# The first convolution and its gate move among the last feature groups, weight transfers are issued in four lots, and two batches take both convolutions first

## The diff under test

Five edits:

- **Order of PE.** Convolution 0 is made after feature group 3 of the last block, ahead of groups 4 to 7, and gate 0 after group 5. Convolutions 1 and the first half of 2 follow the last group, then gate 1, then the rest.
- **ACT.** The GeLU of each 128 features waits for its own group; the first runs ahead of gate 0, the other three behind it.
- **DVE.** Convolution 0 and the diagonals go among the last `fm_out`; convolution 2 stands behind the `gmul` of gate 0. In batches 2 and 5 both convolutions are taken ahead of the first and second `mul`, where one stood behind the first `mul` and the other behind the first scan.
- **POOL.** The 20 weight transfers are issued in four lots of 5, one behind each of casts 0 to 3.
- **Places.** The first convolution now takes banks 0 and 1, and `xc0` and `xc1` change places in memory. The pairs of banks follow a written table at the first four holders and the same turn of four after.

```diff
-CONVS_AFTER = {1: [3], 9: [8], 10: [9]}
-
-STEPS = [("conv", n_, half_) for n_ in range(3) for half_ in range(2)]
-for g_ in range(24):
+CONVS_AFTER = {0: [2], 1: [3], 9: [8], 10: [9]}
+
+STEPS = [("conv", 0, 0), ("conv", 0, 1), ("gate", 0, 0), ("gate", 0, 1), ("conv", 1, 0), ("conv", 1, 1), ("conv", 2, 0),
+         ("gate", 1, 0), ("gate", 1, 1), ("conv", 2, 1), ("conv", 3, 0), ("conv", 3, 1)]
+for g_ in range(2, 24):
...
+PAIR_OF = [0, 0, 2, 0] + [(2, 6, 4, 0)[k_ % 4] for k_ in range(len(HOLDERS) - 4)]
...
-            for i in range(20):
-                e.dma_start(out=wbf_d[i * 128:(i + 1) * 128, :], in_=wst_d[i * 128:(i + 1) * 128, :]).then_inc(d_cv[i], 16)
...
                     e.tensor_copy(out=xcb[n % 4].full(), in_=xc[n % 4].full()).then_inc(s_xcb, 1)
+                    if n < 4:
+                        to_bf16(5 * n, 5 * n + 5)
...
+            last = fm_before(7)
+            e.wait_ge(s_fme, last + 1)
+            e.wait_ge(s_pads, 4)
+            steps(0, 2)
+            fm_group(7, 4, last + 4)
+            qk_transpose(30)
+            fm_group(7, 5, last + 5)
+            e.wait_ge(d_wbd, 16)
+            steps(2, 4)
+            qk_transpose(31)
+            fm_group(7, 6, last + 6)
+            fm_group(7, 7, last + 7)
+            steps(4, len(STEPS))
...
-            part2(30)
-            part2(31)
-            gelu()
...
+            part2(30)
+            gelu(0)
+            gate(0, 0)
+            gate(0, 1)
+            part2(31)
+            for cc in range(1, 4):
+                gelu(cc)
...
                     first, second = CONVS_BESIDE_ROOTS.get(b + 1, (None, None))
-                    mul(g)
+                    if first and FIRST_GATES[b + 1] == 0:
+                        conv(first)
+                        mul(g)
+                        conv(second)
+                        first = second = None
+                    else:
+                        mul(g)
...
             conv(0)
+            fm_out(7, 4, fm_before(7) + 4)
+            fm_out(7, 5, fm_before(7) + 5)
             diagonals(1)
+            fm_out(7, 6, fm_before(7) + 6)
+            diagonals(2)
+            fm_out(7, 7, fm_before(7) + 7)
+            diagonals(3)
+            e.wait_ge(s_fme, 48)
             conv(1)
```

More of the change, by code:

```diff
@@ L97 @@
 assert sorted(s_[1] for s_ in HOLDERS if s_[0] == "conv") == list(range(16))
+PAIR_OF = [0, 0, 2, 0] + [(2, 6, 4, 0)[k_ % 4] for k_ in range(len(HOLDERS) - 4)]
+HOLDER_BEFORE = [max([j_ for j_ in range(k_) if PAIR_OF[j_] == PAIR_OF[k_]] + [-1]) for k_ in range(len(HOLDERS))]
 def late_units(tb):
@@ L301, in build_program @@
         LI.append(at_.take(f"li{i}", 1024, F32))
-    xc = [(B if i < 2 else C).take(f"xc{i}", 1024, F32) for i in range(4)]
+    xc = [(B if i < 2 else C).take(f"xc{i}", 1024, F32) for i in (1, 0, 2, 3)]
+    xc[0], xc[1] = xc[1], xc[0]
     LR = [C.take(f"lr{i}", 1024, F32) for i in range(3)]
@@ L347, in pair_of @@
     def pair_of(s):
-        return (4, 0, 2, 6)[HOLDER[s if s[0] == "gate" else s[:2] + (0,)] % 4]
+        return PAIR_OF[HOLDER[s if s[0] == "gate" else s[:2] + (0,)]]
     def PB(s):
@@ L561, in _, with to_bf16 @@
             e.dma_start(out=WP.full(), in_=w_proj[:, :]).then_inc(d_wp, 16)
-            for i in range(20):
-                e.dma_start(out=wbf_d[i * 128:(i + 1) * 128, :], in_=wst_d[i * 128:(i + 1) * 128, :]).then_inc(d_cv[i], 16)
+            def to_bf16(lo, hi):
+                for i in range(lo, hi):
+                    e.dma_start(out=wbf_d[i * 128:(i + 1) * 128, :], in_=wst_d[i * 128:(i + 1) * 128, :]).then_inc(d_cv[i], 16)
             for k, s in enumerate(STEPS):
@@ L759, in _ @@
                     ssq(blk + 1)
[L760 to L764, removed]
             def qk(n):
@@ L929, in gate, with pair_free @@
                 i_.then_inc(s_rp, 1)
[L931 to L952, removed]
+            def pair_free(k):
+                if HOLDER_BEFORE[k] >= 0:
+                    b = HOLDERS[HOLDER_BEFORE[k]]
                     if b[0] == "conv":
@@ L956, in _, with steps @@
                         e.wait_ge(s_ra, 2 * b[1] + b[2] + 1)
-                if s[0] == "conv":
-                    conv(s[1], s[2])
-                else:
-                    gate(s[1], s[2])
+                elif PAIR_OF[k] == 0:
+                    e.wait_ge(s_vx, 31)
+                    e.wait_ge(s_qn, 31)
+                elif PAIR_OF[k] == 2:
+                    e.wait_ge(s_vx, 32)
+                    e.wait_ge(s_qn, 32)
+                elif PAIR_OF[k] == 6:
+                    e.wait_ge(s_qke, 32)
+                    e.wait_ge(s_col, 8)
+                else:
+                    e.wait_ge(s_fme, 48)
+            def steps(lo, hi):
+                for s in STEPS[lo:hi]:
+                    if s in HOLDER:
+                        pair_free(HOLDER[s])
+                    if s[0] == "conv":
+                        conv(s[1], s[2])
+                    else:
+                        gate(s[1], s[2])
+            last = fm_before(7)
[11 more added lines that the diff above has]
+            steps(4, len(STEPS))
             e.wait_ge(s_ra, 48)
@@ L1062, in part2, with gelu @@
                 act(KT[blk].c(i * 128, (i + 1) * 128), PSB(7, 512, [[1, 128]]), AF.Copy).then_inc(s_qke, 1)
-            def gelu():
-                e.wait_ge(s_fme, 48)
+            def gelu(cc):
+                e.wait_ge(s_fme, fm_before(7) + 4 + cc + 1)
                 table("gelu")
-                for cc in range(4):
-                    act(GX[cc].full(), GX[cc].full(), AF.Gelu).then_inc(s_gelu, 1)
+                act(GX[cc].full(), GX[cc].full(), AF.Gelu).then_inc(s_gelu, 1)
             squares(0, 0)
@@ L1163, in _ @@
                     roots(g // ROOTS - 1)
-                if g != 1:
+                if g > 1:
                     gate(g, 0)
@@ L1434, in _ @@
                     diagonals(0)
-            for j in range(4, 8):
-                fm_out(7, j, fm_before(7) + j)
             def conv(n):
@@ L1512, in _ @@
             conv(0)
+            fm_out(7, 4, fm_before(7) + 4)
+            fm_out(7, 5, fm_before(7) + 5)
             diagonals(1)
+            fm_out(7, 6, fm_before(7) + 6)
+            diagonals(2)
+            fm_out(7, 7, fm_before(7) + 7)
+            diagonals(3)
+            e.wait_ge(s_fme, 48)
             conv(1)
-            diagonals(2)
-            diagonals(3)
-            conv(2)
             for g in range(24):
```

## What the kernel has to compute

```python
hn = rms_norm(h, mix_norm)
q, k, v, xr, xg = split(hn @ w_in)
q, k = axial_rope(rms_norm(q)), axial_rope(rms_norm(k))
y_attn = block_attention(q, k, v)                 # 4096 keys, 2048 own queries
xc = conv1d(xr, conv_w, width 4, pad (2, 1)) + conv_b     # depthwise
r, i = sigmoid(xc @ wa + ba), sigmoid(xc @ wx + bx)       # per direction, 8 blocks of 64
a = exp(8 * r * log_sigmoid(lam))
u = sqrt(1 - a*a) * (i * xc)
hr = scan_forward(a[0], u[0]) + scan_backward(a[1], u[1]) # h[t] = a[t] h[t-1] + u[t]
y = concat(rms_norm(y_attn), rms_norm(hr * gelu(xg)))
h = h + y @ w_out
h = h + square(relu(rms_norm(h) @ w_up)) @ w_down
h = h + sigmoid(rms_norm(h) @ w_ple_gate) * (p @ w_ple_proj)
out = rms_norm(h)
```

## Baseline

| | us |
|---|---|
| three runs of the kernel before | 1400.32, 1401.19, 1466.78 |
| median | 1401.19 |
| the profiled execution | 1402.51, span of its slowest core (core 6) 1401.0 |
| spans of the 8 cores | 1390.2 to 1401.0 |
| PE, ACT, DVE, POOL busy | 1226.5 (88%), 906.0 (65%), 615.1 (44%), 460.2 (33%) |
| chain that ended last, by engine | PE 72%, ACT 14%, issue 7%, DVE 5% |

### One profiled run, no edit

The page is one execution under the profiler, slowest core; times in us unless marked ns, Lnnn a source line. Parts: engine busy times, 40 slices in busy tenths (PEclk is TensorE's granted clock), DMA queues, the critical chain, the costliest instruction groups (busy, mean ns, idle before and its releaser), DMA issues.

```text
span 1401.0 us, 35725 instructions; the slowest of 8 cores (1390.2 to 1401.0 us)
## 1 busy us (share of the span) xinstructions
PE 1226.5 (88%) x13643; PEld 518.1 (37%) x13688; DVE 615.1 (44%) x870; ACT 906.0 (65%) x1127; POOL 460.2 (33%) x460
## 2 busy tenths in 40 slices
PE   3799997674477779999998999999889999999995
PEld 2455543231122223444433344443334434444442
DVE  2668976989922202322216343121624321364226
ACT  4565658798999997665676765667777677230014
POOL 1335582121021105432214743221464320246312
PEclk9999999797698999999999999999999999999998
DMA  9922129999910232223221253322124242354441
GB/s 177 226 58 57 16 31 119 107 109 117 106 32 1 65 147 69 92 97 117 93 92 62 72 173 126 125 92 92 62 70 152 92 153 92 121 154 184 150 151 60
DMA packets 25875, 144.03 MB, mean 103 GB/s; under 512 B 4976, under 2 KB 6128, under 8 KB 13424
## 3 DMA queue, kind: packets, MB, share of 16 engines
q1 hardware_dynamic: 20160, 110.29, 22.7%
q0 software_dynamic: 5552, 31.46, 17.8%
HBM read 164.81 MB, written 29.36 MB: 139 GB/s over the span
## 4 chain that ended last, share of the span: by engine, by line
PE 72%; ACT 14%; issue 7%; DVE 5%; DMA 1%; POOL 1%; ACTq 0%; DVEq 0%; POOLq 0%
PE ps L667 71%; ACT PT L989 7%; ACT la L989 2%; ACT lr L989 1%; ACT L996 1%; DMA xT<-xT 1%; DVE HF L1482 1%; DVE gz L1297 1%; DVE H L1297 1%; DVE xc L1294 0%; ACT sqx L989 0%; DVE gz L1291 0%; POOL xcb L574 0%; DVE yan L1297 0%; DVE fgh L1291 0%
## 5 line engine op out<-in xcount | busy, mean ns | idle before, releaser
L989 ACT ACTIVATE PT<-ps,misc 128x1024 bf16<-128x1024 f32 x512 | 536.6, 1125 | 194.7 <-PE ps L667 194.6
L667 PE MATMUL ps<-hb,ring 128*32 128x512 bf16 (+1 forms) x3646 | 230.7, 386 | 7.8 <-DVE gz L1291 7.1
L667 PE MATMUL ps<-AT,ring 128*32 128x512 bf16 (+1 forms) x3033 | 232.8, 379 | 0.5 <-issue 0.2
L667 PE MATMUL ps<-QT,KT 64*128 64x512 bf16 x1024 | 172.1, 392 | 63.8 <-ACT PT L989 59.1
L667 PE MATMUL ps<-PT,VX 128*32 128x512 bf16 x3072 | 219.2, 392 | 0.5
L480 POOL TENSOR_TENSOR AT<-rl 128x512 bf16<-128x512 f32 x128 | 138.3, 1082 | 181.9 <-DVE rl L1294 181.9
L1294 DVE TENSOR_SCALAR rl<-ps 128x512 f32<-128x512 f32 x128 | 88.3, 691 | 205.3 <-PE ps L667 200.9
L1291 DVE TENSOR_TENSOR gz<-ps,rr 128x512 f32<-128x512 f32 x64 | 44.2, 691 | 281.1 <-PE ps L667 278.7
L667 PEld LDWEIGHTS ps<-AT,ring 128*32 128x32 bf16 (+1 forms) x3040 | 106.5, 97 | 114.9 <-issue 1.7
L667 PEld LDWEIGHTS ps<-hb,ring 128*32 128x32 bf16 (+1 forms) x3648 | 103.8, 98 | 117.1 <-issue 18.6
L667 PEld LDWEIGHTS ps<-QT,KT 64*128 64x128 bf16 x1024 | 37.7, 94 | 196.0 <-issue 196.0
(11 more groups left out here) (137 smaller groups left out, 1428.5 us busy)
## 6 DMA issues: line engine op xcount, KB each, us to landing
ring<-wbf SPq DMA_DIRECT2D x80, 1024.0 KB, 4.8
wbf<-wst POOLq DMA_DIRECT2D x20, 1024.0 KB, 102.9
H<-xT SPq DMA_DIRECT2D x4, 2048.0 KB, 10.9
xT<-xT POOLq DMA_DIRECT2D x7, 1024.0 KB, 10.2
out<-H SPq DMA_DIRECT2D x24, 256.0 KB, 6.6
tab<-rope SPq DMA_DIRECT2D x8, 256.0 KB, 8.4
wsf<-w_xr SPq DMA_DIRECT2D x4, 512.0 KB, 8.4
wsq<-w_q SPq DMA_DIRECT2D x4, 512.0 KB, 17.8
```

Source lines behind the costliest of these rows:

```text
L667: return e.matmul(out, lhsT=lhsT, rhs=rhs, start=start, stop=stop)
L989: return e.activation(out=out, in_=in_, func=func, **kw)
```

## Forecast, written ahead of the run

The recurrence stage was taken to end with ACT's last root, ACT being tied to a nearly gapless DVE. Gains of 2.5 + 2.6 + 2.8 = 7.9 us from the median 1401.2 gave 1393.3 us, range 1386 to 1399.

## Timing with the edit

Change in run time: -0.39%.

The changed kernel takes 1395.01 us (median of 13 runs, 1391.94 to 1424.84), the kernel before 1400.02 us (median of 13 runs, 1398.04 to 1478.1). The ratio is 0.9961, with an interval of 0.9952 to 0.9969: of 1400 us that is **5.5 us faster, 4.3 to 6.7**.

A forecast was written before the change was run, and what follows sets the result against it.

The forecast's parts named there:

- The start: Beginning of the recurrence stage: convolution 0 and gate 0 made sooner bring gates 2 and 3 to ACT 2.5 us sooner.
- The lots: POOL's 20 weight-transfer issues in four groups of 5, about 2.5 us each: costing nothing to 0.3 us.
- The rival of the held casts: POOL's issues wait for DVE's operations, a lot takes 8.7 us and delays casts: 1402.3 us, chance 7%.
- the rule on transfers issued beside VectorE: POOL's issues could wait for VectorE's shared port: at five times the price, a lot about 12 us, time about 1415.
- Batch 2: Convolutions taken sooner on DVE: ACT would gain 5.8 us, but DVE, tied to it in batch 3, only 2.6.
- The three gains of DVE: In batch 2: 0.67 us waiting for a root, 1.19 for convolution 8, 0.78 from one shorter scan; sum 2.6.
- the forecast's upper bound of 5.3: Most that batch 2 could give, in us, with both scans short and convolution 10 at full TensorE clock.
- The tie to DVE in batch 3: ACT's wait for DVE's `mul` (the `lr` buffer) there grows from 3.0 to some 6 us, making DVE late.
- Batch 5: ACT's two gate waits, 3.31 us, vanish, less some 0.5 us as its fourth square waits for a `mul`: 2.8 us.
- only the start counts: Rival: the batches' waits turn up again one gate later, at convolution 8 or the first `mul`: 1398.7 us, chance 13%.
- ACT's waits all go: Rival: DVE turns out no limit and ACT gains 14.9 us, for 1386.3 us; chance 10%.
- The gain isn't carried: Rival: something behind the recurrence stage holds a fixed time, so the kernel stays at 1401 us; chance 6%.

The follow-up runs named there:

- the start alone: The changed kernel with DVE's order in batches 2 and 5 as before, so only the new beginning and the issue lots remain: 1397.32 us, ratio 0.9985 to the kernel before.
- convolution 10 early: The changed kernel with convolution 10 made on PE ahead of gate 12 instead of behind it: 1390.95 us, ratio 0.9933 to the kernel before.
- the fastest version: The changed kernel with convolution 10 on PE ahead of gate 12 and DVE's `gmul` 0 behind its copy of convolution 2: 1387.94 us, ratio 0.9922 to before.

## Review

### Why the prediction was right or wrong, step by step

**The start, 2.5 us forecast, 2.8 measured.** Right in its mechanism and size: the start alone is worth 2.9 us. Cast 1 was held as said (1.90 us against 1.84), and taking the `gmul` out of its way gave 0.8 us. The forecast times of this part (first tanh by 204, gate 2 at 222.6 us) are 0.6 and 0.8 us early against core 5, but there the last projection matmuls also stand 1.1 us later than in core 6 of before.

**The lots, nothing forecast.** Right. A lot takes 2.42 to 2.52 us, and one lot of 20 gives the same time. The rival of the held casts and the rule on transfers issued beside VectorE both needed the issues to get slower; with 2.43 us beside a whole `gmul` neither did. (Five issues at the rival's 1.7 us are 8.5 us and not 8.7, which changes nothing.) The Trainium skill, "SBUF — State Buffer", section "Who interferes with whom", says that an operation of VectorE with both inputs in SBUF contends with GpSimd's reads, and not with what only writes; the casts at 1.84 to 1.90 us and the issues at their old price agree.

**Batch 2, 2.6 us forecast, 0.9 measured** (3.7 at the mark behind the roots of batch 3, less 2.8 of the start). This is the step that failed. The forecast for ACT, 5.8 us there, came exactly: 8.6 less 2.8 at the mark ahead of the roots of batch 2. The three gains of DVE, 0.67 + 1.19 + 0.78, came too: in core 6 after, both waits are gone and the scan of gate 5 takes 2.35 us. Two things were wrong in what ties DVE to the other engines, in opposite directions.

- An idle time was left out. DVE had waited 3.05 us for ACT's root ahead of the first `mul` of the batch, and a sooner ACT removes that. The windows of the earlier trace rows end at 288 us and begin again at 294; what lies between was read by no window. It holds 4.6 us of DVE's idle time, here the window and the row of DVE, core 6 before:

```profile
288.00:294.00 6.00, 6.00 (x22) 2.33 (x21) 1.41 (x2) 5.99 (x8) 1.08 (x1) 0.72 0.99 109
```

```profile
291.24 1.22 DVE L1291 TENSOR_TENSOR li<-li,lr 128x1024 f32<-128x1024 f32 x1 [3.06 <-ACT lr L989]
```

- The wait of 1.69 us at 294.15 us, for convolution 10, was to move along. It grew. It is a row of core 6, whose granted clock read 0.51 from 289 to 292 us, where core 0 had 1.00 (the forecast set its 6.3 us beside the 0.77 of a window that ends at 288 us, before it); only core 2 waited like it, and six cores did not. After the change all wait about 4.1 us, because the `mul` in front of convolution 10 got earlier than the chain from the copy of convolution 9, by gate 12, to convolution 10 did. Clock and chain have 1.8 and 2.3 us of it. The `mul` in front also takes 2.06 us in place of 1.22, beside a cast.

With these rows the gain of DVE in core 0 is 0.67 + 1.48 + 0.78 + 3.05 − 0.84 − 4.07 = 1.1 us, and the mark says 0.9. In core 6, from which the forecast was made, it is 0.67 + 1.19 + 0.78 + 3.06 − 0.83 − 2.51 = 2.4, and the mark (133.5 to 128.5 us) says 2.2. That this is close to the forecast of 2.6 is luck: what was left out and what grew nearly cancel there. The 5.1 us with convolution 10 early lie near the forecast's upper bound of 5.3 by luck as well, since that bound was made of short scans and a full clock, and not of the idle time for the root.

**The tie to DVE in batch 3, "from 3.0 to some 6 us".** The direction is right, but the number is 4.46, under the 5 us or more that was to show it; in six cores it comes from 1.36.

**Batch 5, 2.8 us forecast, 3.2 measured** at the medians, 2.4 in cores 4 and 6. The wait of the fourth square was forecast at 0.5 us; those two cores have 0.59 us, the others none. The two kinds of cores differ in which operation goes first, a cast of POOL or a scan of DVE: of the cores after, just those two have the cast at 1.84 us, the six others at 3.97 to 3.98. After the change, DVE and then POOL of core 5, which lacks the wait:

```profile
316.00 1.22 DVE L1310 TENSOR_TENSOR li<-li,lr 128x1024 f32<-128x1024 f32 x1
317.14 2.28 DVE L1497 TENSOR_TENSOR_SCAN HF<-la,li 128x1024 f32<-128x1024 f32 x1
```

```profile
316.28 3.98 POOL L579 CAST xcb<-xc 128x1024 bf16<-128x1024 f32 x1 [17.44 <-DVE xc L1313]
```

and the same scan in core 4, behind a cast of 1.84 us:

```profile
315.83 3.12 DVE L1497 TENSOR_TENSOR_SCAN HF<-la,li 128x1024 f32<-128x1024 f32 x1
```

**Sum.** 2.8 + 0.9 + 3.2 = 6.9 us at the medians, 6.8 over the stage's mean, 5.5 in the time (4.3 to 6.7). What lies between 6.8 and 5.5 is within the spread of what stands before and behind the stage, and no run separates it from a loss of its own; the issuing in lots is not it, as one lot gives the same ratio. Of the rivals, "only the start counts" had the right kind of loss, a wait that turns up again later, but named convolution 8 or the first `mul` where it was convolution 10, and it would have taken batch 5's gain too. "ACT's waits all go" did not happen, and even the fastest version gains 10.9 of its 14.9 us. "The gain isn't carried" fell with 5.5 us in the time.

### What to carry to other kernels

Where two engines wait for each other in turn, list every idle time of both in the stage, with windows that leave no stretch out and in several cores, ahead of a sum: a gain of one engine removes the other's waits for it and exposes whatever it waits for next. A row of one core is not the kernel; a wait that two cores have and six lack says that the next limit is close. When an instruction is moved sooner, follow what it waits for back through the banks it needs, and move the producer too: the convolution moved on PE gave 0.7 us of the stage before the change and 3.8 after it.

### What the hardware showed that was not expected

- A cast of POOL takes 1.04 us alone or beside a copy out of PSUM, 1.84 to 1.90 us when it is asked for during a `mul` or `gmul` of DVE, 2.84 when it is asked for as a scan begins (cast 8, in all cores), and 3.98 us when the scan behind a `mul` gets in ahead of it. Which of the two goes first differs between cores of one run. It moves the stage by 0.9 us: 175.9 against 176.8 after.
- The wait can fall on DVE as well: the `mul` at 284.03 us lasts 2.06 us rather than 1.22, beside a cast that began at 283.17.
- 14 matmuls more in an idle time of 4.26 us made the 40 behind it 1.3 us shorter in core 5, with the granted clock at 1.00 in place of 0.54; the 40 take 8.81 us in all eight cores, against 10.07 to 10.60.
